# Seven products of quarters for the neighbourhood values and for the GLA half of the output projection

## The diff under test

The values' projection becomes a fifth group `NEAR_V` of seven products of quarters, with sums of the tokens in column order (`column_sum`). Its products are spread around the first scores and GLA's transposes. The GLA share becomes two halves of the columns with seven products each, in 14 of the turns of the loop, with sums of `yT_gla` and `w_og` made by VectorE; each product is added to one quarter of the residual directly, in two banks that take turns, so that no bank is kept. Banks are dealt out anew: `Y_BANK`, which held banks 7 and 1, is bank 7 alone. The residual's second load now waits for `products(NEAR_V, 5)`. GpSimd's bias sums no longer wait for `sums(NEAR_K, 4)`.

```diff
-GLA_BANK = [0] * 6 + [2, 3]
-Y_BANK = [7, 1]
+Y_BANK = 7
...
+SHARE_ORDER = [(h, p) for h in range(2) for p in (1, 2, 6, 5, 7, 3, 4)]
+SHARE_TURNS = [3, 4, 5, 6, 7, 9, 10, 11, 12, 14, 15, 16, 17, 18]
+def share_bank(h, p):
+    return h if p in (1, 6, 7, 4) else 1 - h
...
+        def share_tokens(p):
+            if p in (1, 2, 4):
+                return yT_gla[:, 0 if p == 1 else 2:2 if p == 1 else 4, HALF_T if p == 4 else 0:T if p == 4 else HALF_T]
+            return y_sum[{5: 1, 6: 2, 7: 3, 3: 4}[p]]
...
-            def columns_stationary(b):
-                if b >= UNIT_BANKS:
-                    pe.wait_ge(unit_evicted, nv_evicted(b - UNIT_BANKS))
-                w = w_buf[groups[6][1]]
-                for k in range(KC):
-                    mm = pe.matmul(pbank[b % UNIT_BANKS][:], hT_cols[:, k, b * P:(b + 1) * P], w[:, k],
-                                   start=(k == 0), stop=(k == KC - 1))
-                mm.then_inc(unit_done, 1)
...
-            for b in range(2):
-                columns_stationary(b)
+            product(NEAR_V, 1)
+            product(NEAR_V, 2)
+            pe.wait_ge(sums_done, sums(NEAR_V, 2))
+            pe.wait_ge(unit_evicted, kept(NEAR_V, 1))
+            product(NEAR_V, 6)
             pe.wait_ge(y_done, 16)
             na_scores(0)
             na_scores(1)
+            pe.wait_ge(block_joined, joined(NEAR_V, 2))
...
-            for b in range(2, 4):
-                columns_stationary(b)
+            pe.wait_ge(unit_evicted, kept(NEAR_V, 6))
+            product(NEAR_V, 7)
+            product(NEAR_V, 5)
+            pe.wait_ge(sums_done, sums(NEAR_V, 4))
+            pe.wait_ge(unit_evicted, kept(NEAR_V, 7))
+            product(NEAR_V, 4)
+            pe.wait_ge(block_joined, joined(NEAR_V, 5))
+            product(NEAR_V, 3)
             na_scores(2)
             na_scores(3)
...
             def gla_share(n):
-                j, part = divmod(n, 2)
...
-                    mm = pe.matmul(pbank[GLA_BANK[j]][:], yT_gla[:, k, t * P:(t + 1) * P],
-                                   w_og[part][:, k % 2, half * 512:(half + 1) * 512], start=(k == 0), stop=(k == KC // 2 - 1))
+                h, p = SHARE_ORDER[n]
+                if n >= 2:
+                    pe.wait_ge(og_added, n - 1)
...
+                for tile in range(2):
+                    for k in range(2):
+                        mm = pe.matmul(pbank[share_bank(h, p)][:, tile * 256:(tile + 1) * 256], a[:, k, tile * P:(tile + 1) * P],
+                                       w[:, k], start=(p in (1, 2, 5) and tile == 0 and k == 0), stop=(tile == 1 and k == 1),
+                                       skip_group_check=p in (6, 7, 4, 3))
+                mm.then_inc(og_done, 1)
...
-                if 3 <= i < NU + 2:
-                    gla_share(i - 3)
+                if i in SHARE_TURNS[:-1]:
+                    gla_share(SHARE_TURNS.index(i))
...
-                    if b == 0 and pair >= 2:
-                        pe.wait_ge(yn_evicted, pair - 1)
+                    if u == BLOCKS:
+                        pe.wait_ge(block_joined, joined(NEAR_V, 3))
+                    if u == 2 * BLOCKS:
+                        pe.wait_ge(v_vec, 4 * (BLOCKS - 1))
+                    if b == 0 and pair >= 1:
+                        pe.wait_ge(yn_evicted, pair)
...
-            v_evict(0)
-            v_evict(1)
+            keep(NEAR_V, 1)
+            keep(NEAR_V, 6)
...
             na_exp(0)
             na_exp(1)
-            v_evict(2)
-            v_evict(3)
+            keep(NEAR_V, 7)
+            keep(NEAR_V, 4)
...
+            dve.wait_ge(wog_in, 32)
+            dve.wait_ge(y_done, 16)
+            share_weight_sums(0)
+            share_weight_sums(1)
...
             for i in range(NU + 5):
                 if i == 2:
                     scale_probs(1)
-                    v_between(2)
+                    y_sums()
+                    join(NEAR_V, 5)
+                    dve.wait_ge(unit_evicted, kept(NEAR_V, 4))
+                    v_between(2, 0)
+                    v_between(3, 0)
+                    join(NEAR_V, 3)
...
-                if i % 2 and i >= 5:
-                    j = (i - 5) // 2
...
+                if i - 1 in SHARE_TURNS:
+                    add_share(SHARE_TURNS.index(i - 1))
```

More of the change, by code:

```diff
@@ L62 @@
 LG = 8 + EXPERTS
-UNIT_BANKS = 2
 GV_BANK = 2
 GV_DONE = 5
-QK, GATE, NEAR_Q, NEAR_K = range(2, 6)
+QK, GATE, NEAR_Q, NEAR_K, NEAR_V = range(2, 7)
 HALF_K, HALF_T, HALF_N = KC // 2, T // 2, 256
@@ L78 @@
 KT_BANK = [6, 7, 4, 5]
-RANK_BANK = [2, 2, 0, 1, 2]
-Y_BANK = [7, 1]
+RANK_BANK = [0, 0, 2, 1, 2]
+Y_BANK = 7
 SHARE_BANK = [1, 2, 6, 3, 7, 5, 0, 4]
@@ L89 @@
             (NEAR_Q, 1), (NEAR_Q, 5), (NEAR_Q, 6), (NEAR_Q, 2), (NEAR_Q, 7), (NEAR_K, 1), (NEAR_Q, 4), (NEAR_Q, 3),
-            (NEAR_K, 2), (NEAR_K, 6), (NEAR_K, 5), (NEAR_K, 7), (NEAR_K, 4), (NEAR_K, 3)]
+            (NEAR_K, 2), (NEAR_K, 6), (NEAR_K, 5), (NEAR_K, 7), (NEAR_K, 4), (NEAR_K, 3),
+            (NEAR_V, 1), (NEAR_V, 2), (NEAR_V, 6), (NEAR_V, 7), (NEAR_V, 5), (NEAR_V, 4), (NEAR_V, 3)]
 KEPT = [(QK, 1), (QK, 6), (QK, 7), (GATE, 1), (QK, 4), (GATE, 6), (GATE, 7), (GATE, 4),
-        (NEAR_Q, 1), (NEAR_Q, 6), (NEAR_Q, 7), (NEAR_K, 1), (NEAR_Q, 4), (NEAR_K, 6), (NEAR_K, 7), (NEAR_K, 4)]
+        (NEAR_Q, 1), (NEAR_Q, 6), (NEAR_Q, 7), (NEAR_K, 1), (NEAR_Q, 4), (NEAR_K, 6), (NEAR_K, 7), (NEAR_K, 4),
@@ L93 @@
+        (NEAR_V, 1), (NEAR_V, 6), (NEAR_V, 7), (NEAR_V, 4)]
 JOINED_BLOCKS = [(QK, 2), (QK, 5), (QK, 3), (GATE, 2), (GATE, 5), (GATE, 3),
-                 (NEAR_Q, 2), (NEAR_Q, 5), (NEAR_Q, 3), (NEAR_K, 2), (NEAR_K, 5), (NEAR_K, 3)]
+                 (NEAR_Q, 2), (NEAR_Q, 5), (NEAR_Q, 3), (NEAR_K, 2), (NEAR_K, 5), (NEAR_K, 3),
+                 (NEAR_V, 2), (NEAR_V, 5), (NEAR_V, 3)]
 SUMS = [("S", 1), ("S", 3), ("S", 2), ("S", 4),
         (QK, 1), (QK, 3), (QK, 2), (QK, 4), (GATE, 1), (GATE, 3), (GATE, 2), (GATE, 4),
-        (NEAR_Q, 1), (NEAR_Q, 3), (NEAR_Q, 2), (NEAR_K, 1), (NEAR_K, 3), (NEAR_K, 2), (NEAR_Q, 4), (NEAR_K, 4)]
@@ L98 @@
-FIRST_BANK, MIDDLE_BANK, OTHER_BANK = ({QK: 0, GATE: 3, NEAR_Q: 1, NEAR_K: 3}, {QK: 1, GATE: 1, NEAR_Q: 4, NEAR_K: 2},
-                                       {QK: 2, GATE: 0, NEAR_Q: 0, NEAR_K: 1})
-TARGET = {1: (0, 0), 2: (0, 0), 6: (0, 1), 3: (0, 1), 7: (1, 1), 5: (1, 1), 4: (1, 0)}
+        (NEAR_Q, 1), (NEAR_Q, 3), (NEAR_Q, 2), (NEAR_K, 1), (NEAR_K, 3), (NEAR_K, 2), (NEAR_Q, 4), (NEAR_K, 4),
+        ("C", 1), ("C", 3), ("C", 2), ("C", 4), (NEAR_V, 1), (NEAR_V, 3), (NEAR_V, 2), (NEAR_V, 4)]
@@ new lines @@
+FIRST_BANK, MIDDLE_BANK, OTHER_BANK = ({QK: 0, GATE: 3, NEAR_Q: 1, NEAR_K: 3, NEAR_V: 0},
+                                       {QK: 1, GATE: 1, NEAR_Q: 4, NEAR_K: 2, NEAR_V: 6},
+                                       {QK: 2, GATE: 0, NEAR_Q: 0, NEAR_K: 1, NEAR_V: 1})
+TARGET = {1: (0, 0), 2: (0, 0), 6: (0, 1), 3: (0, 1), 7: (1, 1), 5: (1, 1), 4: (1, 0)}
+SHARE_ORDER = [(h, p) for h in range(2) for p in (1, 2, 6, 5, 7, 3, 4)]
+SHARE_TURNS = [3, 4, 5, 6, 7, 9, 10, 11, 12, 14, 15, 16, 17, 18]
@@ L103, in products @@
+SUMS += [("share0", 1), ("share0", 3), ("share0", 2), ("share1", 1), ("share1", 3), ("share1", 2),
+         ("Y", 1), ("Y", 3), ("Y", 2), ("Y", 4), ("share0", 4), ("share1", 4)]
+def share_bank(h, p):
+    return h if p in (1, 6, 7, 4) else 1 - h
 def products(g, p):
@@ L110, in kept @@
     return GV_DONE + KEPT.index((g, p)) + 1
[L113 to L118, removed]
 def joined(g, p):
@@ L249, in mixer_and_moe @@
         weight_sum = {g: [None] + [at(kib + 4 * i, HALF_K, HALF_N) for i in range(2)]
-                      for g, kib in ((QK, 160), (GATE, 168), (NEAR_Q, 78), (NEAR_K, 126))}
+                      for g, kib in ((QK, 160), (GATE, 168), (NEAR_Q, 78), (NEAR_K, 126), (NEAR_V, 0))}
+        column_sum = [None, token_sum[2], token_sum[1], token_sum[3], hT[:, HALF_K:, 0:HALF_T]]
+        y_sum = [None] + [at(kib, 2, HALF_T) for kib in (128, 130, 132, 197)]
+        share_sum = [[None] + [at(187 + 4 * h + 2 * i, 2, HALF_N) for i in range(2)] for h in range(2)]
         gla_gb = at(216, DV)
@@ L450, in mixer_and_moe, with tokens @@
         all_k = slice(0, KC)
-        def tokens(p, k):
+        def tokens(g, p, k):
+            whole, part_sum = (hT_cols, column_sum) if g == NEAR_V else (hT, token_sum)
             if p in (1, 2, 4):
-                return hT[:, (0 if p == 1 else HALF_K) + k, (HALF_T if p == 4 else 0):(T if p == 4 else HALF_T)]
-            return token_sum[{5: 1, 6: 2, 7: 3, 3: 4}[p]][:, k]
+                return whole[:, (0 if p == 1 else HALF_K) + k, (HALF_T if p == 4 else 0):(T if p == 4 else HALF_T)]
+            return part_sum[{5: 1, 6: 2, 7: 3, 3: 4}[p]][:, k]
         def quarter(g, i, j):
@@ L473, in target, with share_quarter, share_weights, share_target @@
                 return rg[:, 2 * i:2 * i + 2, j * HALF_N:(j + 1) * HALF_N]
+            if g == NEAR_V:
```

(146 more changed lines are left out.)

## The computation

```python
proj = h @ w_in
na_q, na_k, na_v, g_q, g_k, g_v, g_r, g_lf, g_lb = jnp.split(proj, cuts, axis=-1)
y_na = neighbourhood_attention(nh(na_q), nh(na_k), nh(na_v), rpb)
y_gla = gla_mixer(g_q, g_k, g_v, g_r, ...)
x = x + jnp.concatenate([y_na, y_gla], axis=-1) @ w_out      # both halves 512 wide
x = x + hierarchical_moe(rmsnorm(x, norm_ffn_g), ...)
```

## The kernel as it stood

| what | value |
|---|---|
| time, median of 3 runs | 746.36 us (745.25 to 747.27) |
| the profiled execution's own time | 745.2 us |
| its span in the trace | 742.8 us |
| TensorE (PE) busy | 728.1 us, 98% |
| VectorE (DVE) busy | 237.2 us, 32% |
| ScalarE (ACT) busy | 146.9 us, 20% |
| PE in 185 to 212 us of the span | 27.00 of 27.00 us busy, granted clock 1.00 |
| DVE in 185 to 212 us | 20.98 of 27.00 us |
| ACT in 185 to 212 us | 13.55 of 27.00 us |

### One profiled run, no edit

One profiled execution on the slowest core, in us unless ns is written; L12 is line 12 of the kernel. 1 busy time (PEld: TensorE's weight loads), 2 busy tenths in 40 slices (PEclk: granted clock), 3 DMA queues, 4 the chain that ended last, 5 costly groups with the idle time before them and its releaser, 6 DMA issues.

```text
span 742.8 us, 11529 instructions
## 1 busy us (share of the span) xinstructions
PE 728.1 (98%) x5029; PEld 393.8 (53%) x5029; DVE 237.2 (32%) x499; ACT 146.9 (20%) x315; POOL 79.1 (11%) x79
## 2 busy tenths in 40 slices
PE   9999999999999999999999999999999999999995
PEld 4488888854555565455454454454544544544431
DVE  2884464134773466112112012012111111111205
ACT  2652230223553641000000000000000000000014
POOL 0000040910000210100100101001001010010003
PEclk9999999999999999999999999999999999999998
DMA  9833322140901989999999999999999999999995
GB/s 326 259 113 105 143 95 99 72 179 13 408 33 34 429 325 359 410 429 426 415 428 426 440 422 439 430 431 429 430 422 423 436 422 426 426 425 427 423 367 219
DMA packets 31732, 240.78 MB, mean 324 GB/s; under 512 B 5590, under 2 KB 6998, under 8 KB 21184
## 3 DMA queue, kind: packets, MB, share of 16 engines
q1 hardware_dynamic: 29056, 235.94, 77.2%
q0 software_dynamic: 2480, 4.06, 1.4%
q10 hardware_dynamic: 144, 0.00, 0.0%
HBM read 231.74 MB, written 12.32 MB: 329 GB/s over the span
## 4 chain that ended last, share of the span: by engine, by line
PE 88%; DMA 8%; ACT 2%; DVE 1%; SPq 0%; issue 0%; DVEq 0%
PE bank L1161 26%; PE bank L1181 14%; PE bank L694 13%; PE bank L1102 9%; DMA arena<-in_w_all 6%; PE bank L960 4%; PE bank L705 4%; PE bank L1005 4%; PE bank L748 2%; PE bank L1115 2%; DMA arena<-in_x 1%; PE bank L1170 1%; PE bank L994 1%; PE bank L921 1%; PE bank L979 1%; PE bank L1035 1%
## 5 line engine op out<-in xcount | busy, mean ns | idle before, releaser
L1161 PE MATMUL bank<-arena 128*64 128x512 f32 x1024 | 226.7, 593 | 2.2 <-DMA arena<-in_w_all 2.0
L1161 PEld LDWEIGHTS bank<-arena 128*64 128x64 f32 x1024 | 73.3, 137 | 147.1 <-issue 146.8
L1181 PE MATMUL bank<-arena 128*64 128x512 f32 x512 | 116.9, 598 | 0.2
L694 PE MATMUL bank<-arena 128*128 128x256 f32 x448 | 98.6, 380 | 0.0
L694 PEld LDWEIGHTS bank<-arena 128*128 128x128 f32 x448 | 84.5, 190 | 12.6 <-issue 1.3
L1102 PEld LDWEIGHTS bank<-arena 128*128 128x128 bf16 x1344 | 75.3, 98 | 22.2 <-issue 21.9
L1970 DVE SCALAR_TENSOR_TENSOR arena<-bank,arena 128x256 f32<-128x256 f32 x32 | 15.5, 484 | 215.1 <-ACT arena L1489 215.1
L1489 ACT ACTIVATE arena<-bank,arena 128x256 f32<-128x256 f32 x32 | 15.2, 474 | 337.9 <-PE bank L1161 332.0
L1102 PE MATMUL bank<-arena 128*128 128x128 bf16 (+1 forms) x1344 | 81.6, 217 | 0.0
L1535 DVE TENSOR_TENSOR arena<-arena 128x512 f32<-128x512 f32 (+8 forms) x97 | 69.3, 748 | 12.8 <-ACT arena L1302 6.1
L2145 POOL DMA_INDIRECT y_tok<-arena x31 | 30.3, 976 | 402.2 <-DVE arena L1977 387.3
(11 more groups left out here) (182 smaller groups left out, 503.3 us busy)
## 6 DMA issues: line engine op xcount, KB each, us to landing
arena<-in_w_all SPq DMA_DIRECT2D x47, 2048.0 KB, 28.9
arena<-in_w_all SPq DMA_DIRECT2D x7, 6144.0 KB, 26.0
arena<-in_w_all SPq DMA_DIRECT2D x8, 4096.0 KB, 27.6
arena<-in_w_all SPq DMA_DIRECT2D x19, 1024.0 KB, 9.9
arena<-in_w_in SPq DMA_DIRECT2D x5, 2048.0 KB, 8.4
arena<-in_w_all SPq DMA_DIRECT2D x9, 512.0 KB, 7.7
arena<-in_x SPq DMA_DIRECT2D x8, 512.0 KB, 6.4
arena<-in_w_out SPq DMA_DIRECT2D x4, 1024.0 KB, 15.0
```

The costliest lines, as they stand in the source:

```text
L694: mm = pe.matmul(pbank[product_bank(g, p)][:, tile * 256:(tile + 1) * 256], lhs, rhs, start=(p in (1, 2, 5) and tile == 0 and k == 0), sto ...
L1161: mm = pe.matmul(both, xT[:, k, rows], gate_and_up(e, k)[:, :, cols], start=(k == 0), stop=(k == KC - 1))
L1181: mm = pe.matmul(pbank[down_bank(e)][64 * half:64 * half + 64, :], hidT[:, kc % 2, kc // 2], down_unit(e)[:, kc, half * 512:(half + 1) * 512],
```

## A guess before measuring

TensorE was taken to set the pace where the change acts, about 99% busy at full clock. From 746.4 us, less 5.5 saved, plus 9.0 of waits, the forecast was 749.9 us, range 746.0 to 752.5.

## Measured

New time over old: 1.0071, so slower.

The changed kernel takes 751.73 us (749.16 to 752.73, six runs) against 746.38 us of before (744.44 to 747.27, six runs). The ratio is 1.0071, with a 95% interval of 1.0051 to 1.0092: it is slower by 0.7%, or 5.35 us. The execution that was traced took 749.16 us, the fastest of the six, with a span of 747.4 us (742.8 before).

The account below looks back on a forecast made before the run.

Parts of the forecast that it names:

- one wait: At each new pair's first product, TensorE waits for ScalarE's copy of the last pair's bank; three times, 9.0 us added.
- The size of one gap: TensorE idle before a new pair's first product: transposed probabilities' copy, two exponentials with accumulator reads, bank's copy; 3.0 us.
- The savings: TensorE time removed from the values' projection and the output share by products of quarters; together about 5.5 us.
- the case that the prediction held against its forecast: ScalarE is ahead at the bank's copy, the wait is hidden: 740.9 us; faster by over 0.3% had chance 0.10.
- The projection: Values' projection on TensorE: seven products of quarters cost 24.85 us instead of 27.66 us, 2.8 us saved.
- a wait for a join: In the values' projection, products that now wait for a join give back about 0.4 us of the saving.
- the output share: Output share's turns on TensorE: fourteen new ones take 27.5 us instead of sixteen at 30.6 us, 3.1 us saved.
- VectorE would just keep pace: The added sums and joins go to VectorE, which was expected just to keep pace; no time was added for it.
- the granted clock at 1.00 throughout: TensorE's granted clock was taken as full where the change acts; no term for a lower clock.
- nothing would be won or lost behind the loop: The experts' loads start at this stage's end and shift with it; no time won or lost behind it.

## Afterwards

### Why the prediction was right

- **That the change would be slower, by one wait.** The prediction was 749.9 us, 746.0 to 752.5; the kernel took 751.73 us. The step that decided it held: with one bank for the attention outputs where two had taken turns, the first product of each new pair of heads waits for ScalarE's copy of the last pair's bank. In the trace of the changed kernel TensorE has three gaps of 2.66 us there, 8.0 us in all. Giving the kernel of before that one bank, and nothing else of the change, made it 9.9 us slower (755.57 against 745.71 us); moving that copy a turn earlier in ScalarE's order, in the changed kernel, brought it to 739.26 us and left no gap there. The main cause of the measured loss is therefore this wait, together with the lower clock that came with it, and it is larger than what the products of quarters save.

- **The size of one gap: 3.0 us predicted, 2.66 us measured.** The predicted sum added ScalarE's mean times: 0.586 us for the copy of the transposed probabilities, 1.38 us for two exponentials with their accumulator reads, 1.04 us for the bank's copy. On the chain these were 0.58, 0.99 and 0.92 us, with 0.16 us of issue. Neighbouring instructions on ScalarE overlap in their records (one exponential began at 196.44 us and lasted 0.50 us, and its accumulator read began at 196.83 us), so a sum of means is too long; the exponentials were off most. With the copy put ahead of the exponentials, still with one bank, the three waits shrank to 5.1 us in all and the kernel took 743.58 us, which shows that the waits hold what stands ahead of the copy.

- **The savings: 5.5 us predicted, 6.5 us measured** (745.71 - 739.26 us, with the copy moved a turn earlier and the gaps gone). That run is also the case that the prediction held against its forecast, the wait hidden and the saving left alone, at 740.9 us. The projection was to save 2.8 us, of which 0.4 us would go to a wait for a join; it saved 3.3 us, and no such wait occurred. For the output share 3.1 us were expected: 14 turns at 1.96 us instead of 16 at 1.91 us. A turn took 1.92 us, which alone would save 3.7 us, and with the gaps removed the loop was 3.2 us shorter than before (51.4 against 54.6 us). On the chain the missing 0.5 us lies in two turns without a share: their transposes take 0.59 and 0.63 us instead of 0.44, and in one of them TensorE waits 0.2 us for ScalarE. That VectorE would just keep pace held: its busy time in the loop rose from 36.1 to 42.1 us, and in that loop of 51.4 us no wait on it stands in the chain.

- **What the prediction left out: the clock.** Its sum had the granted clock at 1.00 throughout, as the rows of before show it. In the changed kernel it fell to means of 0.76 and 0.68 over the stretches behind two of the three gaps, and the work there took 3.3 us longer. The gaps taken too long (9.0 us predicted, 8.0 us measured) and the savings taken too small made the sum too high, the missing clock made it too low. So part of the closeness is luck: the prediction's own terms as measured, 746.4 - 6.5 + 8.0, give 747.9 us, and the clock that it did not foresee makes up most of the rest.

- **That nothing would be won or lost behind the loop.** This held: from the end of the loop to the end of the kernel both traces take 504.4 us.

The account with the parts as measured: -6.5 us of savings, +8.0 us of gaps, +3.3 us of lower clock make +4.8 us; the traced spans differ by 4.6 us, the medians by 5.35 us. The traced execution was the fastest of the six, so the lower clock may cost more in the others: between the medians with the copy moved and without, 739.26 and 751.73 us, lie 12.5 us, and the gaps are 8.0 of them. That leaves an estimated 4.5 us for the clock and whatever else differs.

### What to carry to other kernels

When a change needs another PSUM bank and takes it from a pair that took turns, look at where the copy that frees the remaining bank stands in its engine's program order, and add up everything between the event that starts that engine's turn and the end of the copy: in this loop the copy itself had time enough, but it stood one turn too late. Moving it to the turn in which its data is made turned a change of +0.7% into one of -0.95%, still with one bank. Take lengths from the chain rather than from a sum of mean times, and reckon with idle time on TensorE costing more than its length: behind two of the three gaps here the work ran at the lower clock, 3.3 us on top of 8.0 us of gaps.

### What the runs showed of the hardware

TensorE's granted clock can fall behind short gaps in its work. Behind gaps of 2.66 to 2.67 us it fell in two of three cases in the changed kernel and in one of three when the kernel of before had the one bank; behind the three gaps of about 1.7 us, with the copy put ahead of the exponentials, it did not fall, nor in the loops without such gaps. Over the records at the lower clock the mean was 0.57 to 0.63 in windows cut close around them, so mostly at 1.2 of 2.4 GHz, and each stretch cost 1.4 to 1.7 us. The clocks of whole executions fit: the mean was 0.989 to 0.993 in the six runs of the changed kernel, 0.994 to 0.995 in the four of the kernel of before with one bank, and 0.996 to 0.998 in those of the kernel of before and of the changed kernel with the copy moved to either place. What decides whether a gap of 2.66 us is followed by the lower clock was not settled.

The Trainium skill's page "TensorE: Matmul & The Clock Gate", section "A second HAM failure mode: psum-queue depth-cycling", describes a kernel in which small idle times between groups of products, as PSUM banks are cycled, make the clock swing between its two levels. This case's traces agree in part: the gaps come from a bank that is not yet free, and the slow records behind three of the six gaps of 2.66 to 2.67 us show means of 0.57 to 0.63, while behind the other three the clock stayed whole.

The Trainium skill's page "Perfetto Trace Analysis", section "Matmuls", advises to rotate independent groups of products through different banks, so that the copy of one overlaps the next group. The kernel of before with one bank in place of two agrees with it, at a price of 9.9 us. The changed kernel with the copy a turn earlier (739.26 us) shows the other way out: one bank was enough there because other products of TensorE covered the copy (1.04 us, almost all of it under 1.93 us of the share).
